# Dense products of a decoder trunk: tokens parted 288 and 232, and two of six matmuls per step merged into one of 464 columns

### Which function is being tuned?

```python
z = xn @ w_in                                   # layer 0, 1024 x 2560 (and 36 gate columns)
r = xr @ wr; k = xk @ wk; v = xv @ wv           # layer 1, 1024 x 1024 each
... mix @ w_out ... (o * g) @ wo                # out of either mixer, 1024 x 1024

def layer_tail(h, p, g_mlp, w1, w2, g_ple, w_pe, w_pg):
    u = rms_norm(h, g_mlp)
    h = h + jnp.square(jax.nn.relu(u @ w1)) @ w2          # 1024 x 4096, 4096 x 1024
    gate = jax.nn.sigmoid((rms_norm(h, g_ple) @ w_pg).astype(F32))
    return h + (gate * (p @ w_pe).astype(F32)).astype(h.dtype)
```

### What was edited?

The tokens of a tile are parted into 288 (A) and 232 (B) in place of two halves of 260. Heads and rests of the inputs lie in one buffer, so that for part B one matmul with the weights' head streams head and rest together, 464 columns, into two regions of a bank; the weights' rest by the inputs' head (232 columns) goes into the first region. Part A stays three matmuls, of 288 columns. A step is five matmuls. Before a tile is read, VectorE copies B's second region to SBUF and adds it to the first (`join`); the reader waits for `tile_joined` in place of `tile_done`. A and B's first region lie next to each other in PSUM, and so the readers take a tile in one run of 520 columns.

```diff
+NB = 232
+NA = T - NB
...
-                            for w, xs in ((wh, xh), (wh, xl), (wl, xh)):
-                                for hf in range(2):
-                                    mm = pe.matmul(P[:, n // 2 % 2 * 4 + 2 * m + hf, 0:HT], w,
-                                                   xs[:, i * nk + k, hf * HT:(hf + 1) * HT],
-                                                   start=first_k and w is wh and xs is xh,
-                                                   stop=last_k and w is wl)
-                            return mm
+                            xk = x[:, :, i * nk + k, :]
+                            bank = n // 2 % 2 * 4 + 2 * m
+                            out_a = P[:, bank, 512 - NA:512]
+                            out_b = P[:, bank + 1, 0:2 * NB].rearrange("p (i t) -> p i t", i=2)
+                            pe.matmul(out_a, wl, xk[:, 0, 0:NA], start=first_k, stop=False)
+                            pe.matmul(out_b, wh, xk[:, :, NA:T], start=first_k, stop=False)
+                            pe.matmul(out_a, wh, xk[:, 0, 0:NA], start=False, stop=False)
+                            pe.matmul(out_a, wh, xk[:, 1, 0:NA], start=False, stop=last_k)
+                            return pe.matmul(out_b[:, 0, :], wl, xk[:, 0, NA:T], start=False, stop=last_k)
...
+        def join(dve, n, second):
+
+            b = n // 2 % 2 * 4 + n % 2 * 2 + 1
+            dve.wait_ge(tile_done, n + 1)
+            if n:
+                dve.wait_ge(tile_joined, n)
+            dve.tensor_copy(second, P[:, b, NB:2 * NB]).then_inc(second_taken, 1)
+            dve.wait_ge(second_taken, n + 1)
+            dve.tensor_tensor(P[:, b, 0:NB], P[:, b, 0:NB], second, ALU.add).then_inc(tile_joined, 1)
+
         def tile(n):
 
             b = n // 2 % 2 * 4 + n % 2 * 2
-            return P[:, b:b + 2, 0:HT]
+            return P[:, b:b + 2, :].rearrange("p b c -> p (b c)")[:, 512 - NA:512 + NB]
...
-                u = [sb(ctx, f"u{n}{layer}", [128, KC, T], F32R) for n in "hl"]
-                hid = [sb(ctx, f"hid{n}{layer}", [128, HC, T], F32R) for n in "hl"]
+                u_hl = sb(ctx, f"u{layer}", [128, 2, KC, T], F32R)
+                hid_hl = sb(ctx, f"hid{layer}", [128, 2, HC, T], F32R)
+                u, hid = [[x[:, i, :, :] for i in range(2)] for x in (u_hl, hid_hl)]
...
                     for m in range(KC):
-                        dve.wait_ge(tile_done, t_proj + m + 1)
+                        join(dve, t_proj + m, second[:, :])
+                        dve.wait_ge(tile_joined, t_proj + m + 1)
                         dve.wait_ge(sig_ready, sig0 + m + 1)
-                        gv = halves(full[:, m, :])
+                        gv = full[:, m, :]
                         dve.tensor_tensor(gv, gv, tile(t_proj + m), ALU.mult).then_inc(tile_free, 1)
```

More of the change, by code:

```diff
@@ L171, in build @@
         tile_done = sem("tile_done")
+        second_taken = sem("second_taken")
+        tile_joined = sem("tile_joined")
         tile_free = sem("tile_free")
@@ L235, in dense @@
                   part=None, both=(), used=(None, None)):
-            xh, xl = x
             n = first
@@ L428, in tail @@
                 ws = sb(ctx, f"ws_t{layer}", [128, 2, 2, UW], F32R)
-                u = [sb(ctx, f"u{n}{layer}", [128, KC, T], F32R) for n in "hl"]
-                hid = [sb(ctx, f"hid{n}{layer}", [128, HC, T], F32R) for n in "hl"]
+                u_hl = sb(ctx, f"u{layer}", [128, 2, KC, T], F32R)
+                hid_hl = sb(ctx, f"hid{layer}", [128, 2, HC, T], F32R)
+                u, hid = [[x[:, i, :, :] for i in range(2)] for x in (u_hl, hid_hl)]
                 act_ = sb(ctx, f"act{layer}", [128, 2, T])
                 sqr = sb(ctx, f"sqr{layer}", [128, 2, T])
+                second = sb(ctx, f"second{layer}", [128, NB])
                 xs = [x[:, 0:KC, :] for x in hid]
@@ L492, in _ @@
                 def _(pe):
-                    dense(pe, t_out, out, ws, xs, chunk_ready=ready(pe, x_0), part=part)
+                    dense(pe, t_out, out, ws, hid_hl, chunk_ready=ready(pe, x_0), part=part)
                     for b, (up, t, down, t_down) in enumerate(halves_):
@@ L498, in _ @@
                             before[t + 3] = lambda: pe.wait_ge(var_taken, at1 + 1)
-                        dense(pe, t, up, ws, u, chunk_ready=ready(pe, x_1), before=before)
-                        dense(pe, t_down, down, ws, hid, per_group=2, chunk_ready=ready(pe, x_hid[b]))
-                    dense(pe, t_gate, gate, ws, u, chunk_ready=ready(pe, x_2),
+                        dense(pe, t, up, ws, u_hl, chunk_ready=ready(pe, x_1), before=before)
+                        dense(pe, t_down, down, ws, hid_hl, per_group=2, chunk_ready=ready(pe, x_hid[b]))
+                    dense(pe, t_gate, gate, ws, u_hl, chunk_ready=ready(pe, x_2),
                           before={t_gate + 1: lambda: late_pe(pe, at2, bank(t_gate)),
                                   t_gate + 3: lambda: pe.wait_ge(var_taken, at2 + 1)})
-                    dense(pe, t_proj, proj, ws, pls, nk=2, cols=D, times=4, chunk_ready=ready(pe, x_pl))
+                    dense(pe, t_proj, proj, ws, hid_hl, nk=2, cols=D, times=4, chunk_ready=ready(pe, x_pl))
                 @block.scalar
@@ L549, in add_product_tile @@
                     def add_product_tile(t, m):
-                        dve.wait_ge(tile_done, t + m + 1)
-                        hv = halves(h[:, m, :])
+                        join(dve, t + m, second[:, :])
+                        dve.wait_ge(tile_joined, t + m + 1)
+                        hv = h[:, m, :]
                         dve.tensor_tensor(hv, hv, tile(t + m), ALU.add).then_inc(tile_free, 1)
@@ L571, in _ @@
                             if m < HC:
-                                dve.wait_ge(tile_done, t + m + 1)
+                                join(dve, t + m, second[:, :])
+                                dve.wait_ge(tile_joined, t + m + 1)
                                 if m >= 2 or b:
                                     dve.wait_ge(hid_squared, hid0 + HC * b + m - 1)
-                                dve.scalar_tensor_tensor(out=halves(act_[:, m % 2, :]), in0=tile(t + m), scalar=0.0,
-                                                         in1=halves(rstd[:, :]), op0=ALU.max, op1=ALU.mult)\
+                                dve.scalar_tensor_tensor(out=act_[:, m % 2, :], in0=tile(t + m), scalar=0.0,
+                                                         in1=rstd[:, :], op0=ALU.max, op1=ALU.mult)\
                                    .then_inc(tile_free, 1)
@@ L590, in _ @@
                     for m in range(KC):
-                        dve.wait_ge(tile_done, t_gate + m + 1)
-                        dve.tensor_tensor(halves(full[:, m, :]), tile(t_gate + m), halves(rstd[:, :]), ALU.mult)\
+                        join(dve, t_gate + m, second[:, :])
+                        dve.wait_ge(tile_joined, t_gate + m + 1)
+                        dve.tensor_tensor(full[:, m, :], tile(t_gate + m), rstd[:, :], ALU.mult)\
                            .then_inc(tile_free, 1)
                     for m in range(KC):
-                        dve.wait_ge(tile_done, t_proj + m + 1)
+                        join(dve, t_proj + m, second[:, :])
+                        dve.wait_ge(tile_joined, t_proj + m + 1)
                         dve.wait_ge(sig_ready, sig0 + m + 1)
-                        gv = halves(full[:, m, :])
+                        gv = full[:, m, :]
                         dve.tensor_tensor(gv, gv, tile(t_proj + m), ALU.mult).then_inc(tile_free, 1)
@@ L688, in project_in @@
                 ws = sb(ctx, "ws_in", [128, 2, 2, UW], F32R)
-                xs = [sb(ctx, f"x{n}_in", [128, KC, T], F32R) for n in "hl"]
+                x_hl = sb(ctx, "x_in", [128, 2, KC, T], F32R)
+                xs = [x_hl[:, i, :, :] for i in range(2)]
                 zsq = ring[:, 3, 0:2 * T].rearrange("p (j t) -> p j t", j=2)
@@ L731, in _ @@
                         norm_pe(pe, i, e, xn)
-                        dense(pe, first, units, ws, xs, chunk_ready=lambda k: pe.wait_ge(xsplit_ready, x0 + k + 1))
+                        dense(pe, first, units, ws, x_hl, chunk_ready=lambda k: pe.wait_ge(xsplit_ready, x0 + k + 1))
                         pe.wait_ge(stage_in, landed)
@@ L763, in _ @@
                         for m in range(20):
-                            act.wait_ge(tile_done, first + m + 1)
-                            act.activation(halves(Z[:, m, :]), tile(first + m), ACT.Copy).then_inc(tile_free, 1)
+                            act.wait_ge(tile_joined, first + m + 1)
+                            act.activation(Z[:, m, :], tile(first + m), ACT.Copy).then_inc(tile_free, 1)
                             if m % 2:
@@ L783, in _ @@
                         norm_dve(dve, step, i, xn, V_MIX, xs, x0)
+                        for m in range(20):
+                            join(dve, first + m, rstd[:, 0:NB])
```

(22 more changed lines are left out.)

### What does the profiler show before the change?

One profiled execution on the slowest core, in us unless ns is written; L12 is line 12 of the kernel. 1 busy time (PEld: TensorE's weight loads), 2 busy tenths in 40 slices (PEclk: granted clock), 3 DMA queues, 4 the chain that ended last, 5 costly groups with the idle time before them and its releaser, 6 DMA issues. The chain is left out here.

```text
span 2114.7 us, 50213 instructions
## 1 busy us (share of the span) xinstructions
PE 1926.9 (91%) x22747; PEld 1773.4 (84%) x22747; DVE 846.0 (40%) x1169; ACT 656.2 (31%) x1036; POOL 706.4 (33%) x314
## 2 busy tenths in 40 slices
PE   6998796999999999996999989997746999999998
PEld 5995574668999999996899779997235999999998
DVE  2004256864440042236331155652877542033242
ACT  3212244764431233222243232221012332133221
POOL 2320001653434344332143143331821434333332
PEclk9996898999999999998999679999877999999999
DMA  7201982253353222222220000001111232222310
GB/s 207 85 1 56 343 282 62 62 159 123 110 196 132 92 87 94 100 80 53 60 93 29 8 7 4 4 4 48 61 50 39 81 110 88 93 88 93 100 61 41
DMA packets 54432, 184.35 MB, mean 87 GB/s; under 512 B 17287, under 2 KB 28451, under 8 KB 40011
## 3 DMA queue, kind: packets, MB, share of 16 engines
q1 hardware_dynamic: 54218, 181.14, 25.4%
HBM read 173.26 MB, written 16.25 MB: 90 GB/s over the span
## 5 line engine op out<-in xcount | busy, mean ns | idle before, releaser
L324 POOL TENSOR_TENSOR ws_t<-ring,ws_t 128x2048 fp32r<-128x2048 f32 x80 | 368.1, 4601 | 596.5 <-ACT ws_t L297 596.5
L253 PE MATMUL P<-hidh,ws_t 128*128 128x260 f32 x2688 | 436.0, 284 | 10.3 <-DVE hidl L337 10.3
L253 PE MATMUL P<-uh,ws_t 128*128 128x260 f32 x2560 | 416.7, 284 | 6.5 <-DVE ul L393 6.5
L253 PEld LDWEIGHTS P<-hidh,ws_t 128*128 128x128 f32 x2688 | 371.7, 190 | 11.1 <-issue 11.1
L253 PEld LDWEIGHTS P<-uh,ws_t 128*128 128x128 f32 x2560 | 353.9, 189 | 7.8 <-DVE ul L393 7.3
L253 PE MATMUL P<-hidl,ws_t 128*128 128x260 f32 x1344 | 271.7, 284 | 0.0
L253 PE MATMUL P<-ul,ws_t 128*128 128x260 f32 x1280 | 258.2, 283 | 0.0
L297 ACT ACTIVATE ws_t<-ring 128x2048 fp32r<-128x2048 f32 x80 | 152.8, 1910 | 286.4 <-PE P L253 286.4
L253 PEld LDWEIGHTS P<-hidl,ws_t 128*128 128x128 f32 x1344 | 208.0, 189 | 0.0
L253 PEld LDWEIGHTS P<-ul,ws_t 128*128 128x128 f32 x1280 | 197.3, 189 | 0.0
L552 DVE TENSOR_TENSOR h<-h,P 128x520 f32<-128x520 f32 x48 | 33.4, 696 | 337.4 <-PE P L253 337.4
(11 more groups left out here) (353 smaller groups left out, 2994.4 us busy)
## 6 DMA issues: line engine op xcount, KB each, us to landing
ring<-in_weights SPq DMA_DIRECT2D x104, 1024.0 KB, 5.0
ring<-in_rows SPq DMA_DIRECT2D x32, 384.0 KB, 4.7
raw<-in_rows SPq DMA_DIRECT2D x32, 384.0 KB, 4.8
ring<-in_cv_slc SPq DMA_DIRECT2D x64, 128.0 KB, 2.3
full<-in_win_k SPq DMA_DIRECT2D x8, 512.0 KB, 4.0
ring<-in_win_v SPq DMA_DIRECT2D x8, 512.0 KB, 4.4
out_win_k<-in_win_k SPq DMA_DIRECT2D x8, 512.0 KB, 6.0
out_win_v<-in_win_v SPq DMA_DIRECT2D x8, 512.0 KB, 6.6
```

What stands on the lines that cost most here:

```text
L253: mm = pe.matmul(P[:, n // 2 % 2 * 4 + 2 * m + hf, 0:HT], w, xs[:, i * nk + k, hf * HT:(hf + 1) * HT], start=first_k and w is wh and xs is xh,
L324: pool.tensor_tensor(ws[:, u % 2, 1, :], ring[:, u % RING, :], ws[:, u % 2, 0, :].bitcast(F32), ALU.subtract).then_inc(wsplit_ready, 1)
```

### How long did it take before?

| | before |
|---|---|
| median of 3 runs (lowest, highest) | 2115.5 us (2113.93, 2122.37) |
| the profiled execution: span | 2114.7 us |
| TensorE, matmuls (PE): busy, share, instructions | 1926.9 us, 91%, 22747 |
| TensorE, weight loads (PEld): busy, share, instructions | 1773.4 us, 84%, 22747 |
| VectorE (DVE) | 846.0 us, 40%, 1169 |
| ScalarE (ACT) | 656.2 us, 31%, 1036 |
| GpSimd (POOL) | 706.4 us, 33%, 314 |
| mean granted TensorE clock | 0.938 |

### Did it help?

The kernel now needs 0.74% more time.

The changed kernel takes 2132.1 us (median of 4 runs, 2130.58 to 2139.81), the kernel before, measured beside it, 2116.15 us (median of 4 runs as well): the ratio is 1.0074, with a 95% interval of 1.0051 to 1.0098. The change makes the kernel 16 us slower.

A forecast was written before the change was run, and what follows sets the result against it. The prediction took the pitch of the never idle tensor engine's matmuls in the dense stretches to bound the kernel. 2115 us less 74 for the dense steps plus 21 for VectorE's added work gave 2062 us, range 2040 to 2126.

The forecast's parts named there:

- something that doesn't scale with the columns, most likely the weight load ... holds each matmul to about 120 ns: Dense stretches at full clock: 260 columns alone would be 108 ns, but each matmul takes about 120 ns, like 288 columns.
- 47 ns off each of 1664 steps: Dense steps at full clock: 673 ns against 720 with one matmul and weight load fewer; 78 us, about 74 kept.
- the gainful one: Dense steps: dropping one matmul and weight load of six saves time; faster by over 0.5% was given 0.75.
- The reading of VectorE: Added copy and add, 0.8 us a tile, mostly hidden; 13 us more in the last product of both tails.
- The handovers: Between products: some ten handovers gain 0.8 us of latency each, 8 us.
- The strongest way to slower: Dense matmuls: full-clock pitch belongs to columns, or 232 stream worse than 260; about 2136 us; slower by over 0.5%: 0.17.
- 21 us for the joins: VectorE's added work: 13 us in the last product of both tails plus 8 us of latency between products.

### Why was the prediction wrong?

**The main cause.** The time of a dense step goes with the columns that it streams, and the change streams as many as before, 1560. At full clock a step took 720.9 ns and takes 720.0 ns, although it has five matmuls and weight loads in place of six. With VectorE's new copy and add per tile (the joins) left out, the changed kernel took 2115.8 us against 2114.9 us before (ratio 0.9990 to 1.0015). So nothing that can be measured was gained, and the joins are the whole loss of 16 us.

**The step that failed: "something that doesn't scale with the columns, most likely the weight load ... holds each matmul to about 120 ns".** The prediction saw 217 ns for 260 columns at half clock, which is a column a cycle, and 119 ns at full clock, where the columns alone would be 108 ns; it read the difference as a floor of 120 ns that a matmul of 288 columns would just fill, and took 47 ns off each of 1664 steps, 78 us, of which it kept 74. Already the trace of the changed kernel refutes the floor: at full clock 232 columns take 107 ns, below it, and 288 take 133 to 137 ns, above it. When the same columns were streamed in three matmuls of 512 in place of six of 256, a step went from 707 to 697 ns only. That puts the excess at about 0.03 ns a column and 3 ns a matmul. And when the operands were read as adjacent two-byte numbers, 260 columns took 111 ns in place of 120: most of the excess goes with four-byte operands, whether by their reading or by their multiplication. Even the 3 ns didn't come: the matmul of 288 columns behind the one of 232 takes 137 ns, the other two 133 to 134, so some 4 to 5 ns a step are lost there. The cause of that stays open.

The Trainium skill, "TensorE: Matmul & The Clock Gate", section "Wait — 56ns, not 53.3ns?", gives the distance of matmuls as exactly the columns at 1.2 GHz and the columns at 2.4 GHz plus about 2.5 ns. The traces agree at half clock for 260 columns (217 ns), and at full clock for adjacent two-byte operands (111 ns, 2.5 above 108.3). For fp32r they don't, at full clock (120 ns) nor at half clock where matmuls of 130 or 64 columns have a weight load each (213 ns), and there the measurement decides.

The pitch of a single width can't tell a floor from a rate. The trace before had fp32r matmuls of 260 columns only, so the prediction had two readings with the same number, and gave the gainful one three chances in four.

**What held.** The reading of VectorE was right in kind and size: 0.8 us a tile was forecast, 0.88 us came. It costs where VectorE sets the pace, in the last product of either tail (1.46 us a tile before, 2.34 us after): 14 us measured, 13 forecast. With only these 16 tiles put back to two halves without a join, the kernel took 2122.4 us beside 2114.9 us for the kernel before, and about 3.8 of these 7.5 us belong to two semaphore increments a tile that the experiment itself added. Elsewhere a tile of 5.8 us hides the join, as forecast. The handovers were put at ten with 0.8 us each, 8 us; the trace shows the 0.88 us of a last join at two places, after the input projection (TensorE's gap 0.79 to 1.66 us) and after layer 1's projections (1.01 to 1.88 us), 1.7 us in all. Within the tails TensorE's waits for the next product's inputs are the same as before, 10.3 us and 6.5 us.

**The strongest way to slower was the one that came.** The prediction named it, a pitch that belongs to the columns, with 2136 us; 2132.1 us was measured. That the two are so close is in part luck: of its 21 us for the joins, 8 stood for handovers that cost 1.7. What was wrong was the weight, not the list: the range ended at 2126 us, below its own strongest rival.

### What carries over to other kernels?

Before merging matmuls, find out what the pitch goes with: compare two widths at the same clock, since one width can't tell a cost per matmul from a cost per column. Merging pays for what is per matmul alone (here some 3 ns of 120), and work that it pushes to another engine is paid in full wherever that engine sets the pace, even if it is idle half of the time. And a range should reach past the rival that the text itself calls the strongest.

### What did the runs show of the hardware?

- At full clock an fp32r column takes about 0.447 ns, where 2.4 GHz would be 0.417: 118 ns for 256 columns, 120 for 260, 232 for 512, with some 3 ns of each for the matmul itself. Float16 read from the same buffers takes 116 ns for 260 columns with every second number and 111 ns with adjacent ones.
- Short fp32r matmuls, each with its own weight load, don't get below 213 ns at half clock, at 64 columns as at 130, and the granted clock stayed at 0.50 while TensorE issued them without a gap; the kernel took 5990 us in place of 2115. The floor seems to show in the changed kernel too, in its steps at half clock: by the columns 232 would take 193 ns, 20 below the floor, and a step lasts 1.32 us (30.76 to 32.08 us) where six matmuls of 260 took 1.30 us. Why the clock didn't rise was not tried.

```profile
30.57 0.40 PE L262 MATMUL P<-x_in,ws_in 128*128 128x232 f32 x1
30.76 0.46 PE L258 MATMUL P<-x_in,ws_in 128*128 128x288 f32 x1
31.02 0.59 PE L259 MATMUL P<-x_in,ws_in 128*128 128x464 f32 x1
31.41 0.44 PE L260 MATMUL P<-x_in,ws_in 128*128 128x288 f32 x1
31.65 0.44 PE L261 MATMUL P<-x_in,ws_in 128*128 128x288 f32 x1
31.89 0.40 PE L262 MATMUL P<-x_in,ws_in 128*128 128x232 f32 x1
32.08 0.46 PE L258 MATMUL P<-x_in,ws_in 128*128 128x288 f32 x1
```

The rows are the changed kernel's timeline of TensorE. The 20 ns too many sit in the matmul behind the one of 232 columns: 0.26 us from its start to the next, where the other two of 288 take 0.24 us, the time of their columns.

- Two semaphore increments as instructions of their own, with the waits in front of them, held VectorE for 0.24 us a tile.
